# Scores of 128 rows that carry the mask, GpSimd's share of the additions, earlier weight loads, and normed rows transposed by DMA

**Profile.** How to read it: one execution, slowest core, us unless ns; L and a number is a source line. 1 busy time by engine, 2 the same in 40 slices (tenths; PEclk the granted TensorE clock), 3 DMA queues, 4 the chain that set the end, 5 groups by cost and what they waited for, 6 DMA issues and landing times.

```text
span 3918.5 us, 65030 instructions; the slowest of 8 cores (3899.6 to 3918.5 us)
## 1 busy us (share of the span) xinstructions
PE 3606.1 (92%) x18893; PEld 1572.1 (40%) x19254; DVE 2028.8 (52%) x4197; ACT 1908.8 (49%) x3858; POOL 26.2 (1%) x51
## 2 busy tenths in 40 slices
PE   6759899989999999999999999999999999998978
PEld 2324344433444444433344444343344444443333
DVE  2345364464656555464465656465365647456342
ACT  2345446455544536545453545645544554645531
POOL 1000000000000000000000000000000000000000
PEclk8869999999999999999999999999999999999989
DMA  9979843422434342342435343342344434342233
GB/s 230 216 166 170 184 162 105 175 98 108 162 140 170 130 175 98 130 151 108 151 119 203 110 152 139 121 169 78 119 162 153 160 140 162 116 165 97 87 132 137
DMA packets 97263, 562.99 MB, mean 144 GB/s; under 512 B 11823, under 2 KB 13183, under 8 KB 45220
## 3 DMA queue, kind: packets, MB, share of 16 engines
q1 hardware_dynamic: 87316, 529.63, 38.8%
q0 software_dynamic: 9616, 29.18, 5.4%
HBM read 544.96 MB, written 61.87 MB: 155 GB/s over the span
## 4 chain that ended last, share of the span: by engine, by line
PE 75%; DVE 10%; issue 6%; DMA 4%; ACT 4%; DVEq 0%; ACTq 0%; SPq 0%
PE ps L880 29%; PE ps L916 21%; PE ps L1041 7%; PE ps L1020 4%; PE ps L887 3%; PE ps L1029 2%; DVE s_rp L1409 2%; PE ps L906 1%; PE ps L867 1%; DVE s_x L1415 1%; DMA s_x<-w_ada 1%; DMA s_wslot<-wb 1%; DVE s_t L1428 1%; PE ps L840 1%; DMA s_wslot<-wb_in 1%
## 5 line engine op out<-in xcount | busy, mean ns | idle before, releaser
L880 PE MATMUL ps<-s_hT,s_wslot 128*128 128x512 bf16 x5473 | 1287.7, 383 | 46.6 <-DMA s_wslot<-wb 15.8
L1232 ACT ACTIVATE s_Pt<-ps,s_nbias 128x512 bf16<-128x512 f32 (+3 forms) x1280 | 728.7, 621 | 666.9 <-PE ps L1029 357.7
L916 PE MATMUL ps<-s_wslot,s_arena 128*128 128x512 bf16 x4017 | 924.5, 379 | 20.6 <-DMA s_wslot<-wb 16.4
L880 PEld LDWEIGHTS ps<-s_hT,s_wslot 128*128 128x128 bf16 x5632 | 539.8, 99 | 664.8 <-issue 77.2
L916 PEld LDWEIGHTS ps<-s_wslot,s_arena 128*128 128x128 bf16 x4096 | 398.0, 98 | 476.0 <-issue 18.5
L1526 DVE TENSOR_TENSOR s_arena<-s_arena 128x512 bf16<-128x512 bf16 x512 | 217.8, 425 | 636.2 <-ACT s_arena L1247 628.6
L1247 ACT ACTIVATE s_arena<-ps 128x512 bf16<-128x512 f32 x448 | 266.5, 595 | 399.8 <-PE ps L880 399.4
L1041 PE MATMUL ps<-s_Pt,s_Vint 128*128 128x512 bf16 (+3 forms) x1217 | 335.6, 352 | 30.9 <-issue 10.5
L887 PE MATMUL ps<-s_wslot,s_hT 128*128 128x512 bf16 x1507 | 342.2, 382 | 23.1 <-DMA s_wslot<-wb_in 11.5
L1499 DVE TENSOR_TENSOR s_Pt<-s_Pt,s_Mown 128x256 bf16<-128x256 bf16 (+1 forms) x512 | 126.7, 255 | 290.9 <-ACT s_Pt L1232 277.2
L1020 PE MATMUL ps<-s_Qt,s_Kt 64*128 64x512 bf16 (+3 forms) x1280 | 245.0, 356 | 29.1 <-ACT s_Pt L1232 24.2
(11 more groups left out here) (175 smaller groups left out, 3006.8 us busy)
## 6 DMA issues: line engine op xcount, KB each, us to landing
s_wslot<-wb SPq DMA_DIRECT2D x256, 1024.0 KB, 4.9
s_wslot<-wb_in SPq DMA_DIRECT2D x93, 1024.0 KB, 5.5
s_R<-x SPq DMA_DIRECT2D x128, 512.0 KB, 8.5
s_wslot<-wb_out SPq DMA_DIRECT2D x32, 1024.0 KB, 8.7
out<-s_x SPq DMA_DIRECT2D x60, 512.0 KB, 6.3
wb<-w_ff POOLq DMA_DIRECT2D x16, 1024.0 KB, 36.7
s_arena<-w_ada SPq DMA_DIRECT2D x4, 2048.0 KB, 21.2
s_x<-w_ada SPq DMA_DIRECT2D x8, 1024.0 KB, 12.4
```

Source lines behind the costliest of these rows:

```text
L880: mm = e.matmul(ps[k][:, :], lhsT=wv(sl)[:, kc, c0:c0 + 128], rhs=hT[w][:, kc, :], start=(kc == 0), stop=(kc == 7))
L916: mm = e.matmul(ps[k][:, :], lhsT=uT[:, fc, tt * 128:(tt + 1) * 128], rhs=wv(sl)[:, fl, :], start=(fc == 0), stop=(fc == 31), skip_group_c ...
L1232: e.activation(out=Pt[:, (2 * st + par) % NPT, lo:TB], in_=ps[k][:, lo:TB], func=AF.Exp, bias=nbias[:, h:h + 1], scale=1.0).then_inc(free[ ...
```

**Starting point.**

| of the profiled execution | |
|---|---|
| its time; span of the slowest core | 3920.25 us; 3918.5 us |
| PE busy, DVE busy, ACT busy, POOL busy | 3606.1, 2028.8, 1908.8, 26.2 us |
| chain that ended last | PE 75%, DVE 10%, issue 6%, DMA 4%, ACT 4% |
| scores, L1020 (1280 matmuls over 64 rows) | 245.0 us |
| mask, L1029 (768 matmuls over 64 rows) | 150.4 us |
| rows scaled out of PSUM, DVE L1321 and ACT L1116 (128 each) | 48.9 + 48.1 and 46.1 + 46.0 us |
| residual additions, DVE L1415 (120 into x1) | 83.1 us |
| differences of the gate sums, DVE L1445 (32) | 37.8 us |
| all of q1, SyncE's queue | 529.63 MB, 38.8% of 16 engines |

**Computes.**

```python
# x (32, 2048, 1024); per sequence scale, shift and gate from c
h = modulate(rmsnorm(x, g_mix), shift_a, scale_a)
proj = h @ w_in                      # gq, gk, gv, gr, gg, mq, mk, mv
o_gla = rmsnorm(gla_mixer(gq, gk, gv, log_a), g_gla_out) * silu(gr)
# MoBA, 8 heads of 64: a query sees its own block of 256 keys and the 3 earlier
# blocks with the highest gate q . mean(k); all others are masked
s_sel = q_c . k_sel + bias;  s_own = q_c . k_own + bias     # contraction over 64
o_moba = softmax([s_sel, s_own]) @ [v_sel, v_own]
x = x + gate_a * (concat([o_gla, o_moba]) @ w_out)
h = modulate(rmsnorm(x, g_mlp), shift_m, scale_m)
x = x + gate_m * (square(relu(h @ w_ff1)) @ w_ff2)
out = rmsnorm(x, g_final)
```

**Change tried.** Scores: the queries of each head of a pair stand in a tile of 128 rows (`Qa`), 64 of them the head's query; the other 64 are zeros (T < 2) or mask rows, and GpSimd's DMAs stage the keys of one head beside rows that name the key's block (`kst`, in R's space). A score is then one matmul over 128 rows, and the mask matmuls are gone. The transposes on TensorE are gone: SyncE's queue carries a DMA transpose of each 128 rows (`xt`), and VectorE scales the result from SBUF in eight instructions (`hs`). GpSimd makes the residual additions of the output projection, the gate differences and the scaling by g_gla_out (moved from gr to the transposed output). In SyncE's order a weight load stands right behind the last reader of its slot, and the next block's x is loaded from tick 41 on, not 43. The inter-chunk GLA product takes one qB and a zero-padded state.

```diff
+        self.items.append(("hs", 0, 0))
...
+    def sync_items(self):
+
+        order = []
+        for i, it in enumerate(self.items):
+            place = i
+            if it[0] == "w" and i >= self.steady:
+                place = min(i, max(self.steady, self.used_at[it[1], it[2] - 1]))
+            order.append((place, i))
+        return [self.items[i] for _, i in sorted(order)]
...
             add(("rs", f, 1))
+            for c in range(T + 1 if here else 0):
+                self.stage(n, 0, c)
             for tt in range(NT):
                 add(("xs", f, 1, tt))
+            if here:
+                sr = self.wslot(("in", 1024, 512))
+                sv = self.wslot(("in", 512, 512))
+                sq = self.wslot(("in", 0, 512))
+            for tt in range(NT):
+                add(("xt", f, 1, tt))
...
+                add(("hs", f, 1))
...
-                if i * MTICKS // nu == t:
+                if u0 + i * (MTICKS - u0) // nu == t:
...
+                self.used_at[slot] = len(self.items)
...
-                if t == 43:
+                if t == 41:
                     for tt in range(NT):
                         add(("xl", n + 1, tt))
-                if t in (44, 46, 48, 50):
-                    add(("st", n + 1, 0, (t - 44) // 2))
-                if t == 50:
+                if t in (42, 44, 46, 48):
+                    add(("st", n + 1, 0, (t - 42) // 2))
+                if t == 48:
                     add(("rs", n + 1, 0))
-                if t in (51, 53, 55, 57):
-                    add(("xs", n + 1, 0, (t - 51) // 2))
-                if t in (59, 61):
-                    self.tp(n + 1, 0, (t - 59) // 2, [0, 1, 2, 3])
+                if t in (49, 51, 53, 55):
+                    add(("xs", n + 1, 0, (t - 49) // 2))
+                if t in (50, 52, 54, 56):
+                    add(("xt", n + 1, 0, (t - 50) // 2))
+                if t == 60:
+                    add(("hs", n + 1, 0))
...
-                add(("sc", g, st, pr, 2 * j + c, lo, j if mask and j < i1 else None, fix, self.nfix))
+                add(("sc", g, st, pr, 2 * j + c, lo, fix, self.nfix))
+                if pr < 3 and ti % 4 == 3:
+                    self.stage(g, pr + 1, ti // 4)
...
-    t3 = sb("t3", (128, NT, 512), BF16)
-    sig = [sb("sig%d" % i, (128, 512), F32) for i in range(2)]
-    rp = sb("rp", (128, 512), F32)
+    ts = sb("ts", (128, 8, TB), BF16)
+    t3 = ts[:, 0:4, :]
+    sig = [ts[:, 4 + 2 * i:6 + 2 * i, :].rearrange("p k t -> p (k t)").bitcast(F32) for i in range(2)]
...
+    h0 = hT[0][:].rearrange("p k t -> p (k t)")
+    hx = h0.bitcast(F32).rearrange("p (t d) -> p t d", d=D)
+    kst = [R[:, i, :].bitcast(BF16) for i in range(2)]
...
+        def raw(g, w):
+            return ts if w == 0 and g else hT[w]
+
+        def pool_adds(g):
+            return g >= 1
+
+        def scale_gla(e, c):
+            csl = slice(c % NT * 128, (c % NT + 1) * 128)
+            freed(e, ("btr", c))
+            e.wait_ge(bcast_in, 48)
+            e.tensor_tensor(out=attnT[:, 0:4, csl], in0=attnT[:, 0:4, csl], in1=A(goutT, 0, [[4, 128], [1, 4], [0, 128]]), op=ALU.mult).then_inc(go_s, 1)
...
+        def add_residual(e, g, i):
+            ch, tt = i // 4, i % 4
+            freed(e, ("op", g, i))
+            if ch == 0:
+                e.wait_ge(x_in[tt], x_res_count(g))
+                if g and g < nb - 1:
+                    e.wait_ge(x_out[tt], 16 * g)
+            e.tensor_tensor(out=xsum(g)[:, tt, ch * 512:(ch + 1) * 512], in0=R[:, tt, ch * 512:(ch + 1) * 512], in1=rp[i % 2][:], op=ALU.add).then_inc(x1_done, 1)
+
+        def gate_differences(e, g):
+            e.wait_ge(cum_s, 4 * g + 2)
+            for o, last in ((gsp, 63), (eC, 127)):
+                e.tensor_tensor(out=o.rearrange("p (c t) -> p c t", t=128), in0=cum.rearrange("p (c t) -> p c t", t=128),
+                                in1=A(arena, 3072 + last, [[8192, 128], [128, 8], [0, 128]]), op=ALU.subtract).then_inc(cum_s, 1)
...
+                elif it[0] == "xt":
+                    _, m, w, tt = it
+                    e.wait_ge(xs_done[w], 4 * m + tt + 1)
+                    e.dma_start_transpose(out=raw(m, w)[:, :, tt * 128:(tt + 1) * 128], in_=xs[w][:, tt, :]).then_inc(tr_in[w], 16)
...
+            for it in plan.items:
+                kind = it[0]
+                if kind == "ks":
+                    _, g, pr, c = it
+                    if pr == 0 and c == 0:
+                        e.wait_ge(x1_done, 8 * g)
+                        e.wait_ge(khb_in, 16)
+                        e.dma_start(out=kst[0][64:128, :], in_=khb.ap()[:, :]).then_inc(hot_in, 16)
+                        e.dma_start(out=kst[1][0:64, :], in_=khb.ap()[:, :]).then_inc(hot_in, 16)
+                        freed(e, ("K", g, 3))
+                    if pr:
+                        sc_done(e, g, pr - 1, c)
+                    keys = slice(c * TB, (c + 1) * TB)
+                    e.dma_start(out=kst[0][0:64, keys], in_=Kt[0:64, pr, keys]).then_inc(kst_in[c], 16)
+                    e.dma_start(out=kst[1][64:128, keys], in_=Kt[64:128, pr, keys]).then_inc(kst_in[c], 16)
+                elif kind == "op" and pool_adds(it[1]):
+                    add_residual(e, it[1], it[2])
+                elif kind == "gz2" and pool_adds(it[1] - 1):
+                    gate_differences(e, it[1])
+                elif kind == "gla" and it[2] == 7 and it[1] > 0:
+                    scale_gla(e, it[3])
 
...
+                        if i == 0 and kind in ("K", "f1"):
+                            e.wait_ge(hs_s[w], 8 * g + kc + 1)
...
+                    if T >= 2 and kt % 4 == 0:
+                        e.wait_ge(kst_in[kt // 4], 32 * plan.kst[g, pr, kt // 4])
                     for par in range(2):
                         k = begin(e, ("sc", st, par))
-                        r0 = 64 * par
-                        mm = e.matmul(ps[k][:, lo:TB], lhsT=Kt[r0:r0 + 64, pr, kt * 128:(kt + 1) * 128], rhs=Qt[r0:r0 + 64, pr, lo:TB],
-                                      start=True, stop=(mj is None))
-                        if mj is None:
-                            mm.then_inc(full[k], 1)
-                    if mj is not None:
-                        for par in range(2):
-                            k = at["sc", st, par][0]
-                            r0 = 64 * par
-                            hot = A(cb, r0 * 288 + r0 + (2 * pr + par) * 8 + mj, [[288, 64], [0, 128]])
-                            e.matmul(ps[k][:, lo:TB], lhsT=hot, rhs=maskT[r0:r0 + 64, lo:TB], start=False, stop=True).then_inc(full[k], 1)
+                        keys = (kst[par] if T >= 2 else Kt[:, pr, :])[:, kt * 128:(kt + 1) * 128]
+                        e.matmul(ps[k][:, lo:TB], lhsT=keys, rhs=Qa[par][:, pr, lo:TB], start=True, stop=True).then_inc(full[k], 1)
...
-                elif kind == "tp":
-                    _, g, w, half = it
-                    GT, sh0, b = (G1T, 0, g // nblk) if w == 0 else (G2T, 24, g // nblk)
-                    if half == 0:
-                        e.wait_ge(ada_s, 2 * w + 2)
-                    for q in (0, 2):
-                        kc = half * 4 + q
-                        k = ready(e, ("tp", g, w, kc))
-                        e.activation(out=hT[w][:, kc, :], in_=ps[k][:, :], func=AF.Identity, scale=GT[:, kc, b:b + 1],
-                                     bias=adaT[:, sh0 + kc, b:b + 1]).then_inc(free[k], 1)
...
                 elif kind == "Q":
                     _, g, pr, _s = it
                     k = ready(e, ("Q", g, pr))
-                    e.activation(out=Qt[:, pr, :], in_=ps[k][:, :], func=AF.Identity, scale=0.125).then_inc(free[k], 1)
+                    e.activation(out=Qa[0][0:64, pr, :], in_=ps[k][0:64, :], func=AF.Identity, scale=0.125)
+                    e.activation(out=Qa[1][64:128, pr, :], in_=ps[k][64:128, :], func=AF.Identity, scale=0.125).then_inc(free[k], 1)
...
-                    e.activation(out=maskT[:], in_=ps[k][:, :], func=AF.Copy).then_inc(free[k], 1)
+                    for pr in range(4):
+                        ac = e.activation(out=Qa[0][64:128, pr, :], in_=ps[k][64:128, :], func=AF.Identity, scale=cf[64:128, 332 + 2 * pr:333 + 2 * pr])
+                    ac.then_inc(mt_s, 1)
...
-                    e.tensor_scalar(out=xs[w][:, tt, :], in0=src[:, tt, :], scalar1=rstd[w][:, tt:tt + 1], scalar2=None, op0=ALU.mult).then_inc(xs_done[w], 1)
-                elif kind == "tp":
-                    _, g, w, half = it
+                    e.tensor_scalar(out=xs[w][:, tt, :], in0=src, scalar1=rstd[w][:, tt:tt + 1], scalar2=None, op0=ALU.mult).then_inc(xs_done[w], 1)
+                elif kind == "hs":
+                    _, g, w = it
                     GT, sh0, b = (G1T, 0, g // nblk) if w == 0 else (G2T, 24, g // nblk)
-                    if half == 0:
-                        e.wait_ge(ada_s, 2 * w + 2)
-                    for q in (1, 3):
-                        kc = half * 4 + q
```

(71 more changed lines are left out.)

146 lines of the change are left out of this document (71 added, 75 removed).

**Estimate beforehand.** TensorE was taken to bound the kernel, busy 3606 of 3918 us. 3922 - 66 (scores) - 78 (transposes) - 25 (idle before them) = 3753, so about 3755 us, between 3680 and 3850.

**Outcome.** Change in run time: +1.1%.

The changed kernel takes 1.011 times the time of the kernel before, 95% interval 1.0093 to 1.0126. The executions that the ratio rests on took 3962.7 and 3962.83 us, against 3918.1 and 3921.98 us before. Against the forecast of 3755 us some 208 us are missing.

What follows compares the result with a forecast made beforehand.

Steps and rivals of the forecast that it cites:

- The bound: Whole kernel: TensorE, busy 3606 of 3918 us and 75% of the chain, sets the time; its leaving work is the saving.
- GpSimd's additions: Output projection: slower on GpSimd but off the chain if they keep up with one group per 1.76 us; counted as nothing.
- Scores: Score matmuls: 38 us from 384 masked tiles, 38 us from 640 tiles, less 10 us for unmasked; about 66 us saved.
- Transposes: TensorE's transposes: their 78 us go, plus 25 of 63 us idle before them, as the wait partly returns.
- The rival: SyncE's in-order queue: transposes hold up weight loads, 32 sets at 8 us, 256 us, about 4010 us; over 2% slower 0.04.

**Why the prediction was wrong.**

The forecast was 3755 us, and the kernel took 3963 us. The main cause is a wait that the forecast did not have among its terms: the stores of finished rows were queued behind a weight load, and with these stores alone put back early the kernel took 131 us less.

**The bound.** The forecast said that TensorE bounds the kernel and that the sum goes by TensorE's time that leaves. TensorE's busy time did fall, by 65 us, but its idle time rose by 107 us and the time by 42 us. The step that failed is to sum one engine's busy time while a change rearranges the queues and engines that feed it. The front of each block (projections, output projection, gates) has a chain of its own: store out of x1, addition into x1, sum of squares, gates of gr, evictions of gr and qk, first MLP groups.

**The stores, counted as nothing.** The forecast passed over the reordering of SyncE's queue. A weight load that waits for the fourth output group was put ahead of the four stores of the earlier block's output; GpSimd's additions wait for these stores, as they write the same tile. In one front the stores were issued 18 us after their rows were ready, TensorE idled 6.86 us, and its granted clock in that front was 0.93. With the stores alone put back early the kernel took 3831.7 us instead of 3962.7: 131 us, the main cause, shown. With all weight loads put back in the plan's order instead, the kernel took 3933.1 us, as TensorE then waits for weights; so the reordering of the loads as such pays.

**GpSimd's additions, said to be off the chain if they keep up.** As far as it was tested, moving them did no harm of its own: with the stores early and the additions back on VectorE the kernel took 3851.4 us, 20 us more than with them on GpSimd. They are off the chain only once the stores are out of their way. The two gate differences per block that GpSimd makes among them, 1.9 us each, were not tested.

**The gate exponentials, not seen.** The change moved ScalarE's four gate exponentials to between the first two gates of gr, which delays VectorE's evictions, and TensorE waits for the banks. Moved back, on top of the early stores, they gave 51.5 us: 3780.2 us. Both removals together bring the kernel to within 25 us of the forecast, but that nearness is partly luck. With TensorE's own transposes as well the kernel took 3791.7 us, 130 us less than the kernel before, where the forecast credited all of the change but the transposes with 66 us; and the transposes gave 11.5 us where it credited 103. The two errors, 64 us one way and 92 us the other, largely cancel. Of the 64 us that the forecast did not count, some 20 are the additions on GpSimd and some 6 the scores; the rest was not taken apart.

**Scores, said to save 66 us.** The forecast gave a masked tile 0.10 us for the mask pair and 0.06 us for the group of 8 matmuls ahead, and took off 10 us for the unmasked tiles. A masked tile with its group of 8 takes 2.60 us instead of 2.80, and 384 x 0.20 is 77 us. In an unmasked tile the two matmuls follow each other in 0.43 us where they had taken 0.32, but the group ahead takes 1.74 instead of 1.82 us, so the 256 of these lose 0.02 us each, 5 us. That makes 72 us, near the 66. No run changed the scores alone; this point rests on the two traces.

**Transposes, said to save 78 us busy and 25 of 63 us idle.** Mis-sized: in the two surroundings where it was tried, undoing the DMA transposes alone cost 17 us (3848.8 against 3831.7) and 11.5 us (3791.7 against 3780.2), not 103. In the first pair TensorE lost 94.5 us of work and 99.7 us of waits ahead of it, but 134 us of idle time came back ahead of its other groups and they were busy 30 us more; the idle time is mostly for VectorE's evictions at the end of the front. The idle time ahead of the transposes had not belonged to the transposes: it was the wait for VectorE, and whatever stands next on TensorE inherits it. How much of what is left is owed to the eight scalings on VectorE, 2.67 us in a row ahead of the qk evictions, was not tried.

**The rival, transposes that hold up the weight loads.** The forecast named it as the strongest way to a slower kernel, at 8 us for each of 32 sets. Its mechanism is real, though it was not what made this kernel slower: with the weight loads back in the plan's order TensorE waits 81.7 us for weights in the second MLP product, and the reordering removes that. In the kernel as changed the same product waited 11.6 us for them.

**What to carry to other kernels.**

When loads are moved earlier in an in-order queue, list everything that they now stand in front of, and ask for each what waits for it: a store that frees a buffer can be on the path that sets the end. An idle wait ahead of an operation goes with the operation only if the operation causes it; look at what releases it, and if that is another engine's eviction, count it for the next operation in line. And where a change moves several items at once, check each engine's order over one period, not only the operations that are new.

**What the runs showed of the hardware.**

A VectorE operation with two SBUF inputs can be held up while GpSimd adds. The 128 x 64 comparison that makes the block choice took 224 to 227 ns each time before, and 225 to 1392 ns, median 378, in the changed kernel. With the stores early and the residual additions back on VectorE, where GpSimd keeps the gate differences, all but 8 of the 32 took 224 to 227 ns again, and these 8 took 783 to 786 (the changed kernel, then that one):

```profile
L1484 DVE TENSOR_TENSOR s_selt<-s_gmx,s_m x32: 225/378/1392, 556.3 to 3596.5; 128x64 f32<-128x64 f32 x32
L1484 DVE TENSOR_TENSOR s_selt<-s_gmx,s_m x32: 224/225/786, 552.6 to 3481.0; 128x64 f32<-128x64 f32 x32
```

The Trainium skill, SBUF — State Buffer, section "Terms", says that VectorE and GpSimd share a pair of ports held by one of them for a whole instruction, while the other blocks. The trace agrees: in the changed kernel the 16 comparisons that start while no addition or subtraction runs on GpSimd take 225 to 227 ns, and the other 16 take 529 to 1392 ns and end 80 to 83 ns after the GpSimd operation that they met. The longest, 1332 to 1392 ns, met a gate difference of 1.9 us; the 1.27 us additions held others up for 529 to 868 ns in all.

A stall cost TensorE more than its own length. The granted clock was 1.00 over 3340 to 3344 us; then TensorE idled for 6.86 us, and over 3350.75 to 3355.5 the clock was 0.50. Its weight loads came one per 0.43 us (0.15 and 0.28 in the first row), and then, at a clock of 1.00 again, 16 in 3.34 us, one per 0.21 us: the lower and the upper of its two levels, 1.2 and 2.4 GHz.

```profile
3354.15 0.15 PEld L1004 LDWEIGHTS ps<-s_wslot,s_attnT 128*128 128x128 bf16 x1 [0.28 <-issue]
...
3356.39 3.34 PEld L986 LDWEIGHTS ps<-s_wslot,s_hT 128*128 128x128 bf16 x16
```

The 1024 matmuls of the output projection were busy 250.8 us in the changed kernel and 230.5 us with the stores early. Over the span the granted clock was 0.951 in the changed kernel, 0.962 with the stores early, 0.968 with the gates early too, and 0.970 before (each on the core of its page).

Two score matmuls over 64 rows that lie side by side bought nothing here against two over 128 rows: 1.82 + 0.32 + 0.44 = 2.58 us for a group of 8, an unmasked score pair and the pair after it in the kernel before, 1.74 + 0.43 + 0.43 = 2.60 us in the changed one.

```profile
3190.43 1.89 PE L916 MATMUL ps<-s_wslot,s_arena 128*128 128x512 bf16 x8
3192.25 0.39 PE L1020 MATMUL ps<-s_Qt,s_Kt 64*128 64x512 bf16 x2
3192.57 0.60 PE L1041 MATMUL ps<-s_Pt,s_Vint 128*128 128x512 bf16 x2
3193.01 0.38 PE L916 MATMUL ps<-s_wslot,s_arena 128*128 128x512 bf16 x1
```

The DMA transposes of 128 x 1024 bf16 landed in a median of 4.1 us (`hT`) and 5.1 us (`ts`). With the stores early, SyncE's queue carried 222484 packets with the transposes in it and 87316 with them on TensorE.
